# Sample attention: scores and values of head pairs as 32-column stationaries on their own output partitions

**Trace summary.** The page is one execution under the profiler, slowest core; times in us unless marked ns, Lnnn a source line. Parts: engine busy times, 40 slices in busy tenths (PEclk is TensorE's granted clock), DMA queues, the critical chain, the costliest instruction groups (busy, mean ns, idle before and its releaser), DMA issues.

```text
span 2312.5 us, 35072 instructions
## 1 busy us (share of the span) xinstructions
PE 2098.5 (91%) x12499; PEld 1832.8 (79%) x12499; DVE 1607.3 (70%) x3194; ACT 818.7 (35%) x1534; POOL 916.3 (40%) x684
## 2 busy tenths in 40 slices
PE   6997899788899996477799999999999999999997
PEld 6895587666765995366698899998899989989996
DVE  2423356343324899998688888888888888888887
ACT  2313245332233111499233333333334333333333
POOL 0001000000000234200676767776676767767773
PEclk9998999999999998699899999999999999999999
DMA  8211132324260000253999999999999999999995
GB/s 274 89 42 54 61 122 92 119 88 135 66 266 1 1 2 1 86 214 152 361 357 365 361 358 369 354 377 347 367 360 368 364 355 371 354 371 359 366 363 188
DMA packets 193926, 537.68 MB, mean 233 GB/s; under 512 B 19845, under 2 KB 76458, under 8 KB 191658
## 3 DMA queue, kind: packets, MB, share of 16 engines
q1 hardware_dynamic: 119808, 267.53, 32.4%
q0 software_dynamic: 73728, 268.47, 30.4%
q10 hardware_dynamic: 298, 0.55, 0.1%
HBM read 505.35 MB, written 31.15 MB: 232 GB/s over the span
## 4 chain that ended last, share of the span: by engine, by line
PE 45%; DVE 6%; DMA 5%; issue 2%; DVEq 1%; SPq 0%; POOL 0%; ACT 0%; POOLq 0%
PE PS L2200 20%; PE PS L2212 20%; PE PS L2189 4%; DMA u<-in_u_experts 4%; DVE second L1954 2%; DVE first L1953 1%; DVE first L1949 1%; PE PS L1970 1%; DMA gates<-stage 0%; DVE rows L2249 0%; DVE v_l L2290 0%; DVE vacc L2263 0%; POOL rows L1864 0%; DVEq L1954 0%; ACT uT_h L2124 0%
## 5 line engine op out<-in xcount | busy, mean ns | idle before, releaser
L1864 POOL DMA_INDIRECT rows<-in_v_experts,eidx x256 | 426.2, 1665 | 76.8 <-issue 70.5
L1864 POOL DMA_INDIRECT rows<-in_u_experts,eidx x256 | 274.1, 1071 | 207.3 <-POOLq L160 140.8
L2200 PE MATMUL PS<-h_hi,uT_h 128*128 128x384 f32 x1024 | 354.8, 346 | 0.0
L2200 PE MATMUL PS<-h_hi,uT_l 128*128 128x384 f32 x1024 | 344.5, 336 | 0.0
L2200 PE MATMUL PS<-h_lo,uT_h 128*128 128x384 f32 x1024 | 343.3, 335 | 0.0
L2263 DVE SCALAR_TENSOR_TENSOR vacc<-rows,egate,vacc 128x1024 f32<-128x1024 f32 x254 | 329.7, 1298 | 2.2
L2239 DVE TENSOR_TENSOR uT_l<-PS,uT_h 128x512 fp32r<-128x512 f32 x256 | 177.2, 692 | 199.4 <-ACT uT_h L2124 199.3
L2249 DVE SCALAR_TENSOR_TENSOR rows<-rows,htok 128x1024 f32<-128x1024 f32 x256 | 312.3, 1225 | 0.0
L2212 PE MATMUL PS<-v_h,a_h 128*128 128x512 f32 x768 | 311.5, 406 | 0.0
L2212 PE MATMUL PS<-v_l,a_h 128*128 128x512 f32 x768 | 300.7, 391 | 0.0
L2124 ACT ACTIVATE uT_h<-PS 128x512 fp32r<-128x512 f32 x256 | 153.4, 599 | 362.1 <-PE PS L2189 361.9
(11 more groups left out here) (351 smaller groups left out, 3652.0 us busy)
## 6 DMA issues: line engine op xcount, KB each, us to landing
u<-in_u_experts SPq DMA_DIRECT2D x128, 512.0 KB, 7.6
vraw<-in_v_experts SPq DMA_DIRECT2D x128, 512.0 KB, 6.2
gt<-gates SPq DMA_DIRECT2D x32, 768.0 KB, 9.3
gates<-stage SPq DMA_DIRECT2D x5, 4096.0 KB, 11.5
wada_b<-in_w_ada SPq DMA_DIRECT2D x16, 1024.0 KB, 5.2
wada<-in_w_ada SPq DMA_DIRECT2D x8, 1024.0 KB, 10.1
kc<-in_cache_sb_k SPq DMA_DIRECT2D x8, 1024.0 KB, 8.1
vc<-in_cache_sb_v SPq DMA_DIRECT2D x8, 1024.0 KB, 5.5
```

Of the source, the lines that this page charges most:

```text
L1864: pool.indirect_dma_start(out=rows[slot][:], out_offset=None, in_=A["u_experts" if kind == "u" else "v_experts"][0], in_offset=bass.Indire ...
L2200: mm = pe.matmul(PS[:, 1, 0:DN], uT[q % 2][w][:, k, :], h[m][:, k, :], start=k == 0 and (w, m) == PASSES[0], stop=k == KD - 1 and (w, m) = ...
```

**Timings so far.**

| what | value |
|---|---|
| time, median of 3 | 2322.91 us |
| span of the profiled execution | 2312.5 us |
| TensorE busy in the span | 2098.5 us (91%) |
| VectorE / ScalarE busy in the span | 1607.3 us (70%) / 818.7 us (35%) |
| mean granted TensorE clock | 0.969 of full speed |
| first and last start of a key score matmul (L1246) | 456.8 and 617.9 us, 64 records |
| first and last start of a value matmul (L1293, cached values) | 488.5 and 637.5 us, 256 records |

**Task.**

```
all_sb_k = jnp.concatenate([c_sb_k, sb_k], axis=1)      # (8, 512 + 16, 8, 64)
all_sb_v = jnp.concatenate([c_sb_v, sb_v], axis=1)
sb_o = stick_breaking_block(sb_q, all_sb_k, all_sb_v, pos, kp)

def stick_breaking_block(q, k, v, q_pos, k_pos):
    z = jnp.einsum('bqhd,bkhd->bhqk', q, k).astype(jnp.float32) * (SB_HEAD_DIM ** -0.5)
    valid = k_pos[None, :] < q_pos[:, None]
    log_keep = jnp.where(valid, jax.nn.log_sigmoid(-z), 0.0)
    tail = lax.cumsum(log_keep, axis=3, reverse=True) - log_keep
    a = jnp.where(valid, jnp.exp(jax.nn.log_sigmoid(z) + tail), 0.0)
    return jnp.einsum('bhqk,bkhd->bqhd', a.astype(v.dtype), v)
```

**Modification.** Each head pair's scores use a stationary of 32 columns and write partitions 32c to 32c+31 alone, without the zeros and without accumulation over the pairs. The new keys of the step are first copied by VectorE to `knew`. In the values the weights become the stationary (32 columns, those of the pair) and the values move; the pair loop is the inner one. The result, queries on partitions, is copied to SBUF by ScalarE (`ov`), turned back by one transpose, and VectorE copies the parts to `osT`. The cache pieces are turned after the value matmuls, two before that transpose and five after it.

```diff
--- before.py
+++ after.py
@@ -1042,7 +1042,10 @@
     keyT = sb("keyT", 10, [P, CQ, PAST])
     latT = sb("latT", 66, [P, CK, PAST])
     rotT = sb("rotT", 70, [QK, PAST])
-    qblk = sb("qblk", 72, [P, CQ, P])
+    OWNERS = P // CQ
+    qblk = sb("qblk", 72, [P, CQ, OWNERS])
+    knew = sb("knew", 72.5, [P, CQ, STEP])
+    ov = sb("ov", 134.5, [P, P])
     qabs = sb("qabs", 120.5, [P, CK, P])
     qrot = sb("qrot", 121.5, [QK, P])
     olatT = sb("olatT", 123.5, [P, CK, H, P])
@@ -1051,7 +1054,7 @@
     wuv = sb("wuv_again", 203, [P, CK, SBW])
     peak, total, inverse = stat[:, 3, 0:1], stat[:, 4, 0:1], stat[:, 5, 0:1]
     names = ("zeroed qblk_ready q_ready z_psum s_psum z_abs soft1 soft2 soft tail logit a_ready s_peak s_bias "
-             "p_exp p_inv p_ready turned turn0 turn1 ol_psum ol_out os_psum os_out om_psum om_out wuv_in").split()
+             "p_exp p_inv p_ready turned turn0 turn1 ol_psum ol_out ov_psum ov_out os_psum os_out om_psum om_out wuv_in").split()
     S = {n: sem("sa_" + n) for n in names}
     IN = {n: [sem(f"sa_{n}{i}") for i in range(2)] for n in ("kc_in", "vc_in", "cc_in", "kr_in", "new_in")}
     turn = [S["turn0"], S["turn1"]]
@@ -1060,6 +1063,10 @@
 
     def new_cols(b, step=STEP):
         return bass.ds(SEQ + b * step, step)
+
+    def owners(c):
+
+        return slice(c * OWNERS, (c + 1) * OWNERS)
 
     def wide(cols):
 
@@ -1146,7 +1153,7 @@
                     load_keys(it * 2 + e, e)
                     sp.wait_ge(S["ol_psum"], it * 2 + (e - 1))
                     load_latents(it * 2 + e, e)
-                    sp.wait_ge(S["os_psum"], it * 2 + (e - 1))
+                    sp.wait_ge(S["ov_psum"], it * 2 + (e - 1))
                     load_values(it * 2 + e, e)
 
         @block.gpsimd
@@ -1199,6 +1206,8 @@
                 evacuate(act, copy, 0, pair, e, (2, 3), caches)
                 if more:
                     softmax(b + 1)
+                act.wait_ge(S["ov_psum"], b + 1)
+                copy(ov[:], PS[:, 6, 0:P]).then_inc(S["ov_out"], 1)
                 if caches:
                     evacuate(act, copy, 0, pair, e, range(OWN, OWN + KV - 3), caches)
                 if more:
@@ -1243,9 +1252,9 @@
 
                 pe.wait_ge(S["qblk_ready"], b + 1)
                 for c in range(CQ):
-                    pe.matmul(flat[:, 0:PAST], qblk[:, c, :], keyT[:, c, :], start=c == 0, stop=c == CQ - 1)
+                    pe.matmul(flat[owners(c), 0:PAST], qblk[:, c, :], keyT[:, c, :], start=True, stop=True)
                 for c in range(CQ):
-                    pe.matmul(flat[:, PAST:PAST + WIDE], qblk[:, c, :], wide(kT[:, c, new_cols(b)]), start=c == 0, stop=False)
+                    pe.matmul(flat[owners(c), PAST:PAST + WIDE], qblk[:, c, :], wide(knew[:, c, :]), start=True, stop=False)
                 mm = pe.matmul(flat[:, PAST:PAST + WIDE], ident, wide(C["new_drop"]), start=False, stop=True)
                 mm.then_inc(S["z_psum"], 1)
                 pe.wait_ge(S["q_ready"], (b + 1) * 2)
@@ -1287,15 +1296,20 @@
                         pe.wait_ge(IN["vc_in"][e], pair * 16 + 16)
                         pe.wait_ge(S["os_out"], b + 1)
 
-                        for c in range(CQ):
-                            for k in range(KBLK + 1):
+                        def pieces(ns):
+                            if caches:
+                                cache_pieces(e, pair * 16 + 32, ns, lambda n: parity(e, OWN + n, caches),
+                                             lambda n: before(pair, e, OWN + n, caches))
+
+                        for k in range(KBLK + 1):
+                            for c in range(CQ):
                                 v = vc[e][:, k, c * P:(c + 1) * P] if k < KBLK else vnew[e][:, c * P:(c + 1) * P]
-                                mm = pe.matmul(PS[:, 6, c * P:(c + 1) * P], v, aT[:, k, :], start=k == 0, stop=k == KBLK)
-                            if c == CQ - 1:
-                                mm.then_inc(S["os_psum"], 1)
-                            if caches and c:
-                                cache_pieces(e, pair * 16 + 32, ((), (0, 1), (2, 3), (4, 5, 6))[c],
-                                             lambda n: parity(e, OWN + n, caches), lambda n: before(pair, e, OWN + n, caches))
+                                mm = pe.matmul(PS[owners(c), 6, 0:P], aT[:, k, owners(c)], v, start=k == 0, stop=k == KBLK)
+                        mm.then_inc(S["ov_psum"], 1)
+                        pieces((0, 1))
+                        pe.wait_ge(S["ov_out"], b + 1)
+                        pe.transpose(PS[:, 6, P:2 * P], ov[:], ident).then_inc(S["os_psum"], 1)
+                        pieces((2, 3, 4, 5, 6))
 
             loop(pe, body)
 
@@ -1315,10 +1329,10 @@
 
             def queries(b):
 
+                dve.tensor_copy(knew[:], kT[:, :, new_cols(b)])
                 for j in range(2):
                     rows = slice(j * HD, (j + 1) * HD)
-                    diag = qblk[rows].rearrange("p c (h q) -> p (c h) q", q=STEP)[:, j::H + 2, :]
-                    ins = dve.tensor_copy(diag, qT[rows, :, new_cols(b)])
+                    ins = dve.tensor_copy(qblk[rows, :, j * STEP:(j + 1) * STEP], qT[rows, :, new_cols(b)])
                     if j:
                         ins.then_inc(S["qblk_ready"], 1)
                 dve.tensor_copy(qabs[:].rearrange("p c (h q) -> p c h q", q=STEP), qabsT[:, :, :, bass.ds(b * STEP, STEP)]).then_inc(S["q_ready"], 1)
@@ -1365,7 +1379,7 @@
                 dve.wait_ge(S["os_psum"], b + 1)
                 for j in range(2):
                     rows = slice(j * HD, (j + 1) * HD)
-                    own = PS[rows, 6, :].rearrange("p (c q) -> p c q", q=STEP)[:, j::H + 2, :]
+                    own = PS[rows, 6, P:2 * P].rearrange("p (c j q) -> p c j q", c=CQ, j=2)[:, :, j, :]
                     ins = dve.tensor_copy(osT[rows, :, new_cols(b)], own)
                 ins.then_inc(S["os_out"], 1)
```

**Estimate beforehand.** It took TensorE to bound the kernel in the sample stage (busy 53.44 of 60 us). About 2.6 us in six steps, 3.5 in two and 2 at the first scores made 25 us: 2298 us, 2284 to 2317 with 8 chances in 10.

**Outcome.** The kernel now needs 1.0% less time.

The changed kernel takes 2297.18 us (median of 4 runs, 2295.19 to 2298.71), beside 2318.92 us for the kernel before in the runs that stand with it (2313.77 to 2334.07): 21.7 us less. The ratio is 0.990, with a 95% interval of 0.9877 to 0.9924. Ratios here leave disturbed runs out, so they can differ a little from the quotient of two medians.

What follows compares the result with a forecast made beforehand.

Steps and rivals of the forecast that it cites:

- The scores' term: Key and new-key scores on four tiles: 2 us less in each step, on the path, plus 2 us at the first scores.
- The key scores' part: Key scores of a step with four tiles: 1.2 to 2.2 us instead of 3.5.
- the new-key scores': New-key scores of a step with four tiles: 0.3 us lower.
- most of the values' saving would not reach the end: Values save 2.6 us a step, but 0.6 to 1 us survives in the six steps that turn caches.
- The last two steps: Steps that turn no caches: about 2 us of the values' 2.6 survive in each.
- The added work: One transpose, one ScalarE copy and one VectorE copy added: 0.3 us together on the path.
- The sum: About 2.6 us in six steps, about 3.5 us in two, 2 us at the first scores: 25 us, giving 2298 us.
- the wait behind the values: Behind the values TensorE turns cache pieces, whose second bank VectorE empties only after its logit subtraction; the values hid that wait.
- The rival that one tile's records would not overlap with the next one's: In-order issue prevents overlap; new copy, transpose and drained array add 1 to 2 us a step: 2335 us; no separate chance.

**Why the prediction was right in its sum, with terms that were not.**

Below, the stage is the sample attention from the first key score to the first of the `olatT` matmuls, 181.27 us before and 158.28 us after in one execution each. A latent stretch is the 20 matmul records that multiply the turned weights `spT` with the cached latents, eight stretches in all. Pieces are the transposes of cached keys and latents for a later sequence, which go through two PSUM banks; six of the eight steps turn them.

**The main cause.** The 21.7 us come from the key scores and new-key scores. Four head pairs that write 32 partitions each run at the same time on TensorE: from the first key score to the mask matmul a step took 4.30 us before and 1.16 us after, 25.6 us over eight steps, of which the mask matmul behind them gives back 0.6 us. With the scores changed alone the stage fell by 20.4 us (ratio of the time 0.9923, 0.9884 to 0.9963); with the values changed alone by 0.8 us (ratio 0.9988, 0.9974 to 1.0003). With all four pairs' key scores sent to the same 32 partitions, and nothing else altered, the time was 2314.19 us, 17.0 us above the whole change.

**The scores' term was too small.** The prediction gave the scores 2 us a step, on the ground of 64-column matmuls that overlap in part (0.06 and 0.09 us a record instead of 0.11). They saved 3.1 us a step, 25.0 us net in all. It also counted them nine times, once ahead of the loop and once in each of eight steps, where the last step has none: 18 us in all. Eight records in a row on four tiles went four abreast: they took 1.07 us, of which 0.6 us is the last record's own duration. The key scores' part went from 3.44 to 0.89 us up to the new-key scores, where the prediction let 1.2 to 2.2 us stand, and the new-key scores' from 0.86 to 0.28 us, 0.6 us less and not 0.3. The 0.09 us came from matmuls with eight records in a row on one 64-column tile, which bounds another case, and the 0.06 us from two tiles side by side; four side by side took 0.03 us a record in the values (40 in 1.23 us). The Trainium skill's page "TensorEngine Tiling (Array Packing)", section Tiling Modes, states that different tiles can execute in parallel and that a change of tiling mode drains TensorE. The first half agrees with the trace, by the 0.89 us. Of the drain little shows: a latent stretch at full clock that ends in the switch took 2.40 us instead of 2.30, and from the mask matmul, where the columns are 128 again, to the next scores it took 0.30 us instead of 0.22.

**That most of the values' saving would not reach the end was right, and its size a little generous.** The prediction let 0.6 to 1 us of 2.6 survive in each of the six steps that turn cache pieces. It was 0.45 us of 3.2: from the first value matmul to the next turning of the latent group's weights a step took 8.53 us on average before and 8.08 us after. TensorE finishes the 40 records in 1.3 us, then in three of the six steps waits 2.32 us for the bank that VectorE empties only behind its logit subtraction, and in the other three 1.3 us. One step took 9.22 us, since the pieces behind its wait ran at a granted clock of 0.56; with the filler described below the same step took 8.39 us, so by estimate 0.6 us would have survived without it. When the values were slowed to 3.2 us by running each pair's ten records on one tile, that wait shrank to 0.33 us in one such step and its stretch stayed at 8.4 us. When VectorE emptied the first piece earlier, the wait moved to a later piece, 1.13 us, and 0.7 us a step was won. The last two steps, which turn no pieces, were given 2 us each of the values' part and saved 2.4 and 2.7 us.

**A cost that the prediction left out: the clock.** It took TensorE's rate as fixed. It had read a window of 60 us with a clock of 1.00; over the whole stage of the kernel before it was 0.97, and one latent stretch already took 3.59 us. In five of the eight steps after, the latent stretch ran at a granted clock of 0.58 or 0.59, that is for most of it at 1.2 instead of 2.4 GHz, and took 3.9 to 4.0 us instead of 2.3. That is 6.6 us against the change; the switch of columns behind seven of the stretches, 0.1 us each, makes it 7.3 us. Ahead of them TensorE had stood idle in the waits for the banks, 1.3 or 2.32 us at once, and again 1.3 to 1.6 us just before. With sixteen idle transposes a step (the filler) put into the first wait, one such stretch was left in the steps that had them, and the stage fell from 158.28 to 153.60 us; the median of the time was 5.5 us lower, with intervals that overlap. The Trainium skill's page "TensorE: Matmul & The Clock Gate", section Part 1, says that the throttled state is the default and that activity releases it. The traces agree in direction: five of six such stretches were slow behind the waits, and one of six with the first wait filled.

**The added work had about its size, but not its place.** It was put at 0.3 us a step, 2.4 us in all. It cost 2.6 us: ahead of the first seven latent stretches 0.1 to 0.2 us each, 0.8 us together, and 1.8 us once. Ahead of the last latent stretch, where no pieces are turned, the way from the turning of the weights grew from 1.29 to 3.07 us: TensorE comes to the latent weights sooner, while ScalarE, in the order of its program, first takes the exponential of the logits, at 613.08 us, when VectorE has made them, and only then empties the bank of the weights, at 613.63 us.

```profile
613.08 0.64 ACT L1196 ACTIVATE st<-st 128x528 f32<-128x528 f32 x1 [2.39 <-DVE st L1365]
...
613.63 0.58 ACT L1172 ACTIVATE spT<-PS 128x512 f32<-128x512 f32 x1
...
614.26 1.16 PE L1293 MATMUL PS<-spT,cc 128*128 128x128 f32 x8 [2.30 <-ACT spT L1172]
```

**The sum.** Predicted were 25 us and 2298 us; the stage gave 23.0 us and the time 21.7 us. The scores were 7 us too low (18 against 25.0), and the 7.3 us of the clock and the switch were left out: the two cancelled, and the values and the added work came near their terms (7.8 us and 2.6 us, where about 9 and 2.4 were counted). The order of the parts and the wait behind the values were seen rightly; that the sum came so near is in good part luck. So is the nearness of 2298 to the measured 2297.18 us: it was counted from 2322.91 us, and the kernel before measures 2318.92 us in the runs that stand beside. The rival that one tile's records would not overlap with the next one's, 2335 us, is refuted by the 1.07 us.

**What to carry to other kernels.**

When a matmul's output splits into blocks of 32 partitions that need different operands, give each block its own matmul on its own partitions and let neighbours in the instruction order use different blocks: the same eight records took 1.07 us instead of 3.60, and with one shared block for the key scores the time was that of the kernel before within the noise (ratio 0.9983). Before shortening TensorE's work, look which wait it covers: in this kernel 3.2 us less of value matmuls a step laid bare a wait for a bank that another engine empties, and 0.45 us came out. Idle time won on TensorE can be taken back by its clock, so read the granted clock of the stretches behind a new wait before counting a saving.

**What the runs showed of the hardware that was not expected.**

- fp32 matmuls with 32-column stationaries on four output blocks ran almost fully side by side. Eight records of 512 moving columns start four at a time, at 541.02 to 541.05 us and at 541.48 to 541.50 us. They took 3.44 us from the first key score's start to the next group before (570.40 to 573.84) and 0.89 us after (541.02 to 541.91), a factor of 3.9.
- On one tile a 32-column stationary is as slow as a 128-column one: 0.43 us a record of 512 moving columns in both, though its weight load is 0.11 us instead of 0.19.
- A run of records on one tile overlaps the next tile's only near the border: four runs of ten took 3.2 us, where 40 in a row on one tile would take 4.4 us (an estimate from 0.11 us a record) and 40 with the tile changed every two took 1.3 us. In the first ten the next tile began after 0.66 us, with three of the ten still to start.
- A later matmul can start ahead of an earlier one whose tile is busy: with all key scores on one tile, new-key records of the other tiles started at 507.64 us, and the last key score record at 508.07 us.
- Adding 96 useless transposes made the stage 4.7 us shorter in the one execution profiled, as four latent stretches went from 4.0 to 2.4 us and one from 2.3 to 4.4 us.
